# Padding the tiles that TensorE reads, in an eight-core Fourier/RWKV-7 encoder

**Profiler page.** The page is one execution under the profiler, slowest core; times in us unless marked ns, Lnnn a source line. Parts: engine busy times, 40 slices in busy tenths (PEclk is TensorE's granted clock), DMA queues, the critical chain, the costliest instruction groups (busy, mean ns, idle before and its releaser), DMA issues. The chain is left out here.

```text
span 1943.0 us, 30608 instructions; the slowest of 8 cores (1910.0 to 1943.0 us)
## 1 busy us (share of the span) xinstructions
PE 1691.8 (87%) x12913; PEld 1397.4 (72%) x12913; DVE 1022.5 (53%) x1578; ACT 646.8 (33%) x1057; POOL 383.4 (20%) x272
## 2 busy tenths in 40 slices
PE   4987989999999999998699885788888887656898
PEld 3776878888888888886478673467777676556897
DVE  7365244353434344345889831775454448665354
ACT  5224122122212222122456622334444455212243
POOL 0151223223322422220000044211111120310000
PEclk9797878999999999999799997777777788577999
DMA  6042102102201210221432243211111121125693
GB/s 207 11 143 65 41 25 65 44 23 65 65 15 51 65 54 12 66 88 27 125 87 66 65 145 108 60 31 30 33 35 35 35 60 25 39 33 162 226 307 134
DMA packets 207226, 144.49 MB, mean 74 GB/s; under 512 B 106367, under 2 KB 189439, under 8 KB 207090
## 3 DMA queue, kind: packets, MB, share of 16 engines
q1 hardware_dynamic: 199762, 125.23, 23.2%
q0 software_dynamic: 5152, 17.18, 3.1%
q10 hardware_dynamic: 2176, 0.13, 0.1%
HBM read 123.05 MB, written 19.47 MB: 73 GB/s over the span
## 5 line engine op out<-in xcount | busy, mean ns | idle before, releaser
L109 PE MATMUL f_up<-l_x_hi,f_w_hi 128*128 128x512 f32 x704 | 286.5, 407 | 3.7 <-DVE f_t L917 3.7
L110 PE MATMUL f_up<-l_x_lo,f_w_hi 128*128 128x512 f32 x704 | 285.7, 406 | 0.0
L111 PE MATMUL f_up<-l_x_hi,f_w_lo 128*128 128x512 f32 x704 | 285.5, 406 | 0.0
L908 DVE TENSOR_TENSOR f_up<-f_up,everywhere 128x1024 f32<-128x1024 f32 x44 | 54.1, 1231 | 295.5 <-PE f_up L111 295.5
L109 PEld LDWEIGHTS f_up<-l_x_hi,f_w_hi 128*128 128x128 f32 x704 | 137.9, 196 | 36.4 <-issue 4.5
L740 ACT ACTIVATE f_t<-f_up,l_taps 128x1024 f32<-128x1024 f32 x44 | 53.2, 1209 | 329.0 <-DVE f_up L908 329.0
L110 PEld LDWEIGHTS f_up<-l_x_lo,f_w_hi 128*128 128x128 f32 x704 | 137.9, 196 | 32.2 <-issue 0.3
L111 PEld LDWEIGHTS f_up<-l_x_hi,f_w_lo 128*128 128x128 f32 x704 | 137.8, 196 | 32.2
L109 PE MATMUL f_dn<-f_a_hi,f_wo_hi 128*128 128x512 f32 x352 | 140.9, 400 | 12.8 <-DVE f_a_lo L967 6.8
L810 POOL TENSOR_TENSOR f_w_lo<-l_ff_w,f_w_hi 128x1024 fp32r<-128x1024 f32 x42 | 108.3, 2598 | 167.7 <-ACT f_w_hi L732 167.7
L110 PE MATMUL f_dn<-f_a_lo,f_wo_hi 128*128 128x512 f32 x352 | 140.3, 399 | 0.0
(11 more groups left out here) (567 smaller groups left out, 3526.9 us busy)
## 6 DMA issues: line engine op xcount, KB each, us to landing
l_ff_w<-ffn_in SPq DMA_DIRECT2D x44, 512.0 KB, 6.6
everywhere<-ffn_in SPq DMA_DIRECT2D x16, 1024.0 KB, 11.3
f_wo<-ffn_out SPq DMA_DIRECT2D x11, 1024.0 KB, 5.4
l_ff_wo<-ffn_out SPq DMA_DIRECT2D x11, 1024.0 KB, 14.3
l_ff_w<-ffn_in SPq DMA_DIRECT2D x6, 1024.0 KB, 11.5
l_mix_w<-w_rkv SPq DMA_DIRECT2D x10, 512.0 KB, 3.9
fn_x<-fnet_fold SPq DMA_DIRECT2D x8, 512.0 KB, 6.1
fn_xr<-x_feat SPq DMA_DIRECT2D x8, 512.0 KB, 4.8
```

Of the source, the lines that this page charges most:

```text
L109: pe.matmul(out, whi, xhi, start=first, stop=False)
L110: pe.matmul(out, whi, xlo, start=False, stop=False)
L111: return pe.matmul(out, wlo, xhi, start=False, stop=last)
L908: dve.tensor_tensor(flat, flat, rstd[:, :], ALU.mult).then_inc(s_scl, 1)
```

**Starting point.**

| | us |
|---|---|
| runs of the kernel before | 1938.95, 1959.41, 2051.52 (median 1959.41) |
| the profiled execution, its time | 1944.7 |
| the profiled execution, span of its slowest core (5) | 1943.0 |
| spans of its cores | 1910.0 (core 7) to 1943.0 (core 5) |

**Task.**

```python
def fourier_mixer(h, w_o, b_o):
    hg = h.astype(jnp.float32).reshape(b, s, FNET_GROUPS, FNET_GROUP_DIM)
    f = jnp.fft.fftn(hg, axes=(1, 3), norm='ortho').real
    return f.reshape(b, s, d).astype(h.dtype) @ w_o + b_o
...
def conv_ffn(h, w_in, conv_w, conv_b, w_out):
    u = h @ w_in
    u = shift_prev(u) * conv_w[0] + u * conv_w[1] + shift_next(u) * conv_w[2] + conv_b
    gate, val = jnp.split(u, 2, axis=-1)
    return (jax.nn.silu(gate) * val) @ w_out
```

**Change tried.** Five tiles get more room than they use, and the four cosine and product tiles of `fnet` get rows of 576 words in place of 514. Every operation keeps its operands, its sizes and its place: each engine's instructions stand in the same order, under line numbers that are up to two higher. What moves are addresses.

```diff
+    ROW = 576
...
-        bias = b.sb("bias", [P, KT])
-        cs_hi, cs_lo = (b.sb(n, [P, NS, KN], F32R) for n in ("cs_hi", "cs_lo"))
-        ap_hi, ap_lo = (b.sb(n, [P, NS, KN], F32R) for n in ("ap_hi", "ap_lo"))
+        bias = b.sb("bias", [P, 4 * KT])[:, 0:KT]
+        whole = [b.sb(n, [P, NS, ROW], F32R) for n in ("cs_hi", "cs_lo", "ap_hi", "ap_lo")]
+        cs_hi, cs_lo, ap_hi, ap_lo = (v[:, :, 0:KN] for v in whole)
...
-        wn_r = ap_hi[:, :, :].rearrange("p k n -> p (k n)")[:, 0:D]
+        wn_r = whole[2][:, :, :].rearrange("p k n -> p (k n)")[:, 0:D]
...
-        own_rstd = b.sb("own_rstd", [P, WIN + 2])
+        own_rstd = b.sb("own_rstd", [P, 224])[:, 0:WIN + 2]
...
-        place = b.sb("place", [P, 2 * S // P], I32)
+        place = b.sb("place", [P, P], I32)[:, 0:2 * S // P]
...
-                sp.dma_start(fetch[:, :], io["gather"]).then_inc(s_fetch, 16)
+                sp.dma_start(fetch[:, 0:G_VALUE + 1], io["gather"]).then_inc(s_fetch, 16)
...
+FETCH_COLS = 96
...
-        fetch = shared.enter_context(nc.sbuf_tensor("fetch", [P, G_VALUE + 1], I32))
+        fetch = shared.enter_context(nc.sbuf_tensor("fetch", [P, FETCH_COLS], I32))
...
-            mu, pick = top.sb("mu", [P, 4, KT, 2]), top.sb("pick", [P, BLOCKS])
+            mu, pick = top.sb("mu", [P, 4, KT, 2]), top.sb("pick", [P, P])[:, 0:BLOCKS]
```

**Forecast.** PE was taken as the bound, with `feed_forward` as fast as its 3168 large matmuls follow each other. Gains of 10.5 and 0.6 us summed to 11.1, giving 1933.6, say 1934 us; range 1912 to 1962.

**After the run.** Run time went down by 0.58%.

Over 28 runs of each kernel the changed one takes 1936.65 us in the median (1926.85 to 2059.84), the kernel before 1948.90 (1938.17 to 2051.52). The ratio is 0.9942, 95% interval 0.9922 to 0.9963: on the 1944.7 us of the profiled execution that is 11.3 us less, clear of noise and far within 2%. The profiled execution after took 1930.85 us, the span of its slowest core (again 5) 1929.1 us.

What follows compares the result with a forecast made beforehand.

Steps and rivals of the forecast that it cites:

- the step: In `feed_forward`, `f_up` matmuls take 6.6 ns less at full clock: 10.5 us gained, bounds 0 and 10.9.
- `fnet`, 0.6 us: In `fnet`, 192 matmuls of 256 or 258 columns lose the offset, 3.3 ns each: 0.6 us gained, of 0 to 1.3.
- `fnet` fits: Cosine products in `fnet`, operands beginning differently, take 119.6 ns, over half of 226.7, read as fitting slowdown by differing offsets.
- `mp_l`, 64 bytes apart: In `mix_project`, 96 matmuls go from 160 against 224 to 0 against 0: at most 0.6 us, nothing counted.
- The tiles behind: `states`, `recurrence` and output stages move together by 288 bytes: 0 taken, ±4 us kept in the range.
- rival D: The moved tiles cost 4 to 12 us in the last stage: 1938 to 1946 us; chance 0.07.
- Rival A: The `f_up` spacing has another cause, such as neighbouring tiles written or PSUM tiles; nothing moves, 1944.7 us; chance 0.15.
- B: In `feed_forward` the granted clock stays at 0.81 to the stage's end: 83.1 us more, 2027 us; chance 0.09.
- C: In `feed_forward` the stretch at 0.81 shrinks or goes: another 20 us gained, 1914 us; chance 0.11.

Runs made afterwards that it cites:

- all pairs apart: The changed kernel with every operand pair of `f_up`, `f_dn` and `mp_ps` put 32 bytes apart; second run 0.9990 of the kernel before (0.9963 to 1.0017).

**Why the prediction was right, and where not.**

*`f_up` from 233.3 to `f_dn`'s 226.7 ns at the full clock, nothing at 0.81.* Both as measured: 226.7 ns, and 130.70 against 130.66 us for the 480 at the lower clock. The stage gained 12.1 us where the step gave 10.5 and named 9 to 12: the row of `f_up` from 330 us on alone gave 11.8, above the 10.9 that the step had as its upper bound.

*`fnet`, 0.6 us.* This term of the sum missed: 2.87 us for 24 products became 2.89, the gain is 0, the lower bound given. The reading failed there that half the width has half the price; that "`fnet` fits" the rule was no evidence, since the form takes as much with equal offsets.

*`mix_project` and the reading of the rows.* The prediction counted nothing for `mp_l`, 64 bytes apart, having seen no price. In the direction weights behind by 192 there is one of 2.5 ns, on 96 matmuls 0.2 us, so the sum didn't feel it; as a reading it was wrong, and the trace before had it: the three passes with `mp_l` have medians of 229, 232 and 226 ns there, and 227 after. The stage gained 1.5 us, of which this explains a part only.

*The tiles behind.* 761.0 to 760.5 us, `of_up` with a median of 275 ns before and after: rival D didn't come.

*Rival A* (another cause) is refuted by the padding of `fetch` alone, of `pick` alone and by all pairs apart: the same neighbours, and the price goes where the distance goes. The Trainium skill (TensorE: Matmul & The Clock Gate, section "Step-by-step: what each phase is for") has matmul and weight load read SBUF through two independent ports, so that a load takes no read bandwidth from the running matmul. By that the two addresses couldn't matter to each other; the runs differ by 6.6 ns in 226.7, and the measurement decides.

*Rivals B and C* (the granted clock) didn't come either on core 5, which sets the time: 0.81 up to 327 us and 1.00 from there, before and after. That is luck as much as forecast, since it can change from one execution to the next: cores 0 and 1 had 0.81 from 258 to 323 us before and 1.00 after, as C would have it. That the clock can move against such a change is what the times of the kernel with all pairs apart suggest.

The sum said 11.1 us, the ratio says 11.3: nearly the right amount, with a `fnet` term that wasn't there and a `feed_forward` that gave a little more. That the two agree to 0.2 us is luck: the interval of the ratio reaches from 7.2 to 15.2 us, and the pair of profiled executions differs by 13.9.

**What to carry to other kernels.**

Compare the spacing of matmuls of one form at the same granted clock across a kernel: where the same form has two prices, look at where the operands begin. For 512 columns of fp32r at full clock, let moving and weight operand begin at the same rest modulo 256; which rest doesn't matter (0, 32 and 224 were seen), so one padded tile ahead of the right pair can do, but look which later pairs it moves apart. Measure it in the stream at hand: in `feed_forward` and `mix_project` equal rests gave 226.7 ns, in `fnet` 229 to 231. The worth is 3% of such a stream and vanishes at a clock of 0.81 and at 256 columns here; of the whole time less can be left, as the kernel with all pairs apart shows, which lost 0.6% where 1.1 to 1.3 were expected.

**What the runs showed that I had not expected.**

A padding that leaves nothing at a multiple of 256 works for `feed_forward` as well as the one that puts everything there (226.7 ns with all at 224). The distance has a direction: 16 bytes behind cost 6.6 ns, 16 ahead (240) nothing. And cores of the same die needn't have the same clock at the same time: in the execution after, while core 5 had 0.81 from 258 to 327 us, core 6, on the same die, had this:

```profile
258.00:327.00 69.00, 69.00 (x307) 57.11 (x306) 29.14 (x31) 14.73 (x14) 19.96 (x8) 1.00 0.15 46
```
